# Swapped operands in the MLP up projections, and paired state products in the delta rule

**Trace summary.** The page is one execution under the profiler, slowest core; times in us unless marked ns, Lnnn a source line. Parts: engine busy times, 40 slices in busy tenths (PEclk is TensorE's granted clock), DMA queues, the critical chain, the costliest instruction groups (busy, mean ns, idle before and its releaser), DMA issues.

```text
span 2629.9 us, 28489 instructions
## 1 busy us (share of the span) xinstructions
PE 2609.3 (99%) x12292; PEld 2175.0 (83%) x12292; DVE 1448.2 (55%) x1249; ACT 1106.6 (42%) x966; POOL 40.7 (2%) x58
## 2 busy tenths in 40 slices
PE   9999999999999999999999999999999999999998
PEld 7888888888888888888888887887888888888887
DVE  5465555444455445668668796544554544455444
ACT  5444444433344334454235444533344433344433
POOL 0000000000000000001000000000000000000000
PEclk9999999999999999999999999999999999999999
DMA  8544655566555556665334465553655566555664
GB/s 293 191 154 145 202 183 192 177 193 195 194 185 186 186 189 191 227 189 161 111 118 139 124 186 185 178 160 112 190 194 192 184 186 193 197 185 187 184 195 137
DMA packets 121979, 471.54 MB, mean 179 GB/s; under 512 B 7328, under 2 KB 7968, under 8 KB 120704
## 3 DMA queue, kind: packets, MB, share of 16 engines
q1 hardware_dynamic: 119440, 456.62, 54.1%
q0 software_dynamic: 1856, 11.54, 1.2%
q10 hardware_dynamic: 560, 1.57, 0.2%
HBM read 465.51 MB, written 4.19 MB: 179 GB/s over the span
## 4 chain that ended last, share of the span: by engine, by line
PE 96%; DVE 3%; ACT 1%; issue 0%; DMA 0%; POOLq 0%; SPq 0%; POOL 0%; ACTq 0%; DVEq 0%
PE ps L672 29%; PE ps L673 29%; PE ps L676 29%; PE ps L908 1%; DVE conv_out L1895 1%; PE ps L724 1%; PE ps L636 1%; PE ps L794 1%; DVE weights_lo L1683 1%; PE ps L1157 1%; PE ps L1173 1%; PE ps L1077 0%; PE ps L1079 0%; PE ps L1005 0%; PE ps L875 0%; PE ps L866 0%
## 5 line engine op out<-in xcount | busy, mean ns | idle before, releaser
L1683 DVE TENSOR_TENSOR weights_lo<-weights_raw,weights_hi 128x2048 fp32r<-128x2048 f32 x431 | 987.0, 2291 | 961.2 <-ACT weights_hi L1241 961.2
L1241 ACT ACTIVATE weights_hi<-weights_raw 128x2048 fp32r<-128x2048 f32 x431 | 826.3, 1918 | 1156.8 <-PE ps L676 1156.4
L672 PE MATMUL ps<-weights_hi,stationary_hi 128*128 128x512 f32 x2432 | 959.2, 394 | 7.0 <-ACT stationary_hi L1584 2.6
L673 PE MATMUL ps<-weights_lo,stationary_hi 128*128 128x512 f32 x2432 | 948.2, 390 | 0.0
L676 PE MATMUL ps<-weights_hi,stationary_lo 128*128 128x512 f32 x2432 | 749.9, 390 | 0.0
L672 PEld LDWEIGHTS ps<-weights_hi,stationary_hi 128*128 128x128 f32 x2432 | 457.7, 188 | 104.4 <-issue 6.1
L676 PEld LDWEIGHTS ps<-weights_hi,stationary_lo 128*128 128x128 f32 x2432 | 457.1, 188 | 96.2
L673 PEld LDWEIGHTS ps<-weights_lo,stationary_hi 128*128 128x128 f32 x2432 | 457.7, 188 | 92.8 <-issue 0.7
L672 PE MATMUL ps<-weights_hi,hidden_hi 128*128 128x512 f32 x1016 | 395.7, 389 | 0.0
L673 PE MATMUL ps<-weights_lo,hidden_hi 128*128 128x512 f32 x1016 | 395.3, 389 | 0.0
L676 PE MATMUL ps<-weights_hi,hidden_lo 128*128 128x512 f32 x1016 | 312.9, 389 | 0.0
(11 more groups left out here) (313 smaller groups left out, 981.3 us busy)
## 6 DMA issues: line engine op xcount, KB each, us to landing
weights_raw<-in_w SPq DMA_DIRECT2D x128, 1024.0 KB, 5.4
weights_raw<-in_w_in SPq DMA_DIRECT2D x79, 1024.0 KB, 5.2
weights_raw<-in_w_up SPq DMA_DIRECT2D x64, 1024.0 KB, 5.0
weights_raw<-in_w_down SPq DMA_DIRECT2D x64, 1024.0 KB, 5.5
weights_raw<-in_w_out SPq DMA_DIRECT2D x32, 1024.0 KB, 5.5
weights_raw<-in_wk SPq DMA_DIRECT2D x16, 1024.0 KB, 5.6
weights_raw<-in_wv SPq DMA_DIRECT2D x16, 1024.0 KB, 5.5
weights_raw<-in_wq SPq DMA_DIRECT2D x16, 1024.0 KB, 5.5
```

What stands on the lines that cost most here:

```text
L672: pe.matmul(o, xh, WHI[:, slot, j, c * BANK:(c + 1) * BANK], start=first and j == 0, stop=False)
L673: pe.matmul(o, xh, WLO[:, low, j, c * BANK:(c + 1) * BANK], start=False, stop=False)
L1241: act.activation(WHI[:, s % NSPLIT], RAW[:, s % NRAW], ACT.Copy).then_inc(hi_ready, 1)
L1683: dve.tensor_tensor(WLO[:, s % NRAW], RAW[:, s % NRAW], WHI[:, s % NSPLIT].bitcast(F32), ALU.subtract).then_inc(lo_ready, 1)
```

**Timings so far.**

- time, median of 3 runs: 2633.43 us (2629.35 to 2633.47)
- the profiled execution: 2631.68 us
- its span in the profile: 2629.9 us
- TensorE matmul (PE) busy: 2609.3 us, 99% of the span
- TensorE weight load (PEld) busy: 2175.0 us, 83%
- VectorE (DVE) busy: 1448.2 us, 55%
- ScalarE (ACT) busy: 1106.6 us, 42%
- chain that ended last: PE 96%, DVE 3%, ACT 1%
- granted TensorE clock, mean: 0.998 of full speed
- DMA: 471.54 MB, mean 179 GB/s

**Computes.**

```python
def squared_relu_mlp(hn, w1, w2):              # hn (256, 2048), w1 (2048, 8192), w2 (8192, 2048)
    return jnp.square(jax.nn.relu(hn @ w1)) @ w2

def step(S, xs):                               # 8 heads, 4 chunks of 64 tokens, width 128
    q_c, k_c, u_c, w_c, attn_c, gl = xs
    v_new = u_c - jnp.einsum("bhcd,bhde->bhce", w_c, S)
    o = jnp.einsum("bhcd,bhde->bhce", q_c, S) + jnp.einsum("bhcs,bhse->bhce", attn_c, v_new)
    S = S * jnp.exp(gl)[..., None, None] + jnp.einsum("bhcd,bhce->bhde", k_c, v_new)
    return S, o
```

**Change tried.** In the up projections the operands change places: the 128x128 weight tile is stationary, and the activations move. The high and low parts of the activations now lie side by side in one tile `HX`, so that `WHI` meets both in one 512-column matmul, whose halves are added later, and `WLO` meets the high part in a 256-column matmul. They are issued four and four. The result comes out with the hidden width on the partitions, so `turn_hidden` goes. A pass has 512 columns of weights and four steps (eight passes a half, not four), with weight rows of 2 KB in the loads; the square of the norm's factor is applied when the down projection is added to the residual.

In the delta rule the two products with the state are issued in turn, head by head, into different halves of the partitions; the attention inside the chunks is computed once for each pair of chunks; the state's update is left out after the last chunk; one ScalarE instruction replaces eight, and the gate's factor moves to VectorE.

```diff
-        HHI = at("stationary_hi", [P, KT, T], 16, F32R)
-        HLO = at("stationary_lo", [P, KT, T], 32, F32R)
+        HX = at("stationary", [P, KT, 2, T], 16, F32R)
+        HHI, HLO = HX[:, :, 0, :], HX[:, :, 1, :]
...
+            def up_step(s, k, p, arriving=None):
...
+                def both(c, q):
+                    col = (q % 2) * BANK + c * P
+                    return pe.matmul(ps[:, 4 * group + c, :], WHI[:, slot, q // 2, col:col + P], HX[:, nq * k + q, :, :].rearrange("p a t -> p (a t)"), start=(k, q) == (0, 0), stop=False)
+
+                def low_part(c, q):
+                    col = (q % 2) * BANK + c * P
+                    return pe.matmul(ps[:, 4 * group + c, 0:T], WLO[:, low, q // 2, col:col + P], HX[:, nq * k + q, 0, :], start=False, stop=(k, q) == (UPS - 1, nq - 1))
+
+                if k < UPS - 1:
+                    for q in range(nq):
...
+                        for c in range(UPT):
...
+                            both(c, q)
+                        if q == 0:
+                            pe.wait_ge(lo_ready, s + 1)
+                        for c in range(UPT):
+                            mm = low_part(c, q)
...
-                    def turn_hidden(p):
...
-                                    last = pe.transpose(ps[:, g + b, (k % 2) * T + t * P:(k % 2) * T + (t + 1) * P],
-                                                        R[:, t, k * P:(k + 1) * P], IDENT)
...
+                    other = slice(CHUNK - r, P - r)
                     for h in range(HEADS):
-                        pe.matmul(ps[rows, 4 + h // 4, (h % 4) * P:(h % 4 + 1) * P], WT[:, h, t * P + r:t * P + r + CHUNK], ST[:, h, :], start=True, stop=True)
-                    for h in range(HEADS):
-                        last = pe.matmul(ps[rows, 6 + h // 4, (h % 4) * P:(h % 4 + 1) * P], QT2[:, h, t * P + r:t * P + r + CHUNK], ST[:, h, :], start=True, stop=True)
+                        tokens = slice(t * P + r, t * P + r + CHUNK)
+                        pe.matmul(ps[rows, 4 + h // 4, (h % 4) * P:(h % 4 + 1) * P], WT[:, h, tokens], ST[:, h, :], start=True, stop=True)
+                        last = pe.matmul(ps[other, 6 + h // 4, (h % 4) * P:(h % 4 + 1) * P], QT2[:, h, tokens], ST[:, h, :], start=True, stop=True)
...
-                    for h in range(HEADS):
-                        last = pe.matmul(ps[rows, 6 + h // 4, (h % 4) * P:(h % 4 + 1) * P], ATT[rows, t * HEADS + h, r:r + CHUNK], U[rows, t, h, :], start=True, stop=True)
...
+                    if r:
+                        for h in range(HEADS):
+                            last = pe.matmul(ps[:, 6 + h // 4, (h % 4) * P:(h % 4 + 1) * P], ATT[:, t * HEADS + h, :], U[:, t, h, :], start=True, stop=True)
...
+                            act.activation(UB[:, 2 * n:2 * n + 2, :], ps[:, g + 2 * n:g + 2 * n + 2, T:2 * T], ACT.Copy).then_inc(up_moved, 1)
...
+                            dve.tensor_tensor(UZ[:, 2 * n:2 * n + 2, :], ps[:, g + 2 * n:g + 2 * n + 2, 0:T], UB[:, 2 * n:2 * n + 2, :], ALU.add).then_inc(o, 1)
...
+                        dve.scalar_tensor_tensor(UZ[:], UZ[:], 0.0, UZ[:], ALU.max, ALU.mult).then_inc(up_squared, 1)
```

More of the change, by code:

```diff
@@ L29 @@
 AHEAD = 1
+UPS = 4
+UPT = BANK // P
 HEADS = 8
@@ L138, in build @@
         JUNK = at("squares_unused", [P, TT, D], A0 + 64)
+        MLP_JUNK = at("mlp_squares_unused", [P, TT, D], A0 + 48)
         AHI = at("hidden_hi", [P, HK, T], A0 + 0, F32R)
         ALO = at("hidden_lo", [P, HK, T], A0 + 32, F32R)
-        R = at("hidden", [P, TT, COLS], A0 + 64)
+        UB = at("up_second_part", [P, UPT, T], A0 + 64)
+        UZ = at("up", [P, UPT, T], A0 + 68)
         GB = at("final_gain", [P, D], A0 + 72)
@@ L281, in build @@
         ht_lo = sem("ht_lo")
-        relu_done = sem("relu_done")
-        r_turned = sem("r_turned")
+        up_moved = sem("up_moved")
+        up_squared = sem("up_squared")
         at_hi = sem("at_hi")
@@ L370, in build @@
         c_spread = sem("c_spread")
[L371 to L374, removed]
+        uw_done = sem("uw_done")
+        uw_ready = sem("uw_ready")
         state_ready = sem("state_ready")
@@ L379, in build @@
         qs_ready = sem("qs_ready")
-        vn_used = sem("vn_used")
+        state_done = sem("state_done")
+        attn_done = sem("attn_done")
         o_ready = sem("o_ready")
@@ L405, in build @@
         HALF_STEPS = 4 * PS + 2 * (HK // STEP)
-        HALF_PASSES = 6
+        UP_PASSES = HALF // BANK
+        HALF_PASSES = UP_PASSES + 2
         S_IN2, P_IN2 = S_MLP + 2 * HALF_STEPS, P_MLP + 2 * HALF_PASSES
@@ L445, in dw_tap, with blocks @@
             return VEC[:, 2 + k // 124, k % 124:k % 124 + 1]
-        def blocks(w):
-            return w.rearrange("(s j p) n -> s p j n", j=STEP, p=P)
+        def blocks(w, j=STEP):
+            return w.rearrange("(s j p) n -> s p j n", j=j, p=P)
         block = ctx.enter_context(nc.Block())
@@ L470, in load_x, with load_up @@
                 sp.dma_start(X[:, :, cols], x.rearrange("(t p) d -> p t d", p=P)[:, :, cols]).then_inc(x_landed[min(n, 2)], 16)
+            def load_up(s, src):
+                if s >= NRAW:
+                    sp.wait_ge(w_used, s - NRAW + 1)
+                dst = RAW[:, s % NRAW].rearrange("p j (h c) -> p (j h) c", c=BANK)
+                sp.dma_start(dst, src).then_inc(raw_landed[s % NRAW], 16)
             def load_mlp(s0, up, down):
@@ L475, in load_mlp @@
                     h0 = s0 + half * HALF_STEPS
[L476 to L479, removed]
+                    for p in range(UP_PASSES):
+                        c0 = half * HALF + p * BANK
+                        for k in range(UPS):
+                            load_up(h0 + p * UPS + k, blocks(up, KT // UPS)[k, :, :, c0:c0 + BANK])
                     for d in range(2):
@@ L582, in _ @@
             pool.memset(CIN31[:, :, 0:DW - 1], 0.0).then_inc(pad31_ready, 1)
-            pool.wait_ge(wt_done, 1)
+            pool.wait_ge(uw_done, 2)
             pool.wait_ge(exps_ready, 1)
@@ L710, in first_pass @@
                 gemm_pass(s0, p, during, h, src)
+            def up_step(s, k, p, arriving=None):
+                pe.wait_ge(hi_ready, s + 1)
+                slot, low, group = s % NSPLIT, s % NRAW, GROUPS[p]
+                before = [n for n in range(p) if GROUPS[n] == group]
+                nq = KT // UPS
+                def both(c, q):
[6 more added lines that the diff above has]
+                    for q in range(nq):
+                        if arriving is not None:
+                            stationary(arriving, nq * k + q + 1)
+                        for c in range(UPT):
+                            if k == 0 and q == 0 and c % 2 == 0:
+                                pe.wait_ge((out0, out1)[c // 2], before[-1] + 1)
+                            both(c, q)
[3 more added lines that the diff above has]
+                            mm = low_part(c, q)
+                else:
+                    for n in range(2):
+                        for q in range(nq):
+                            if arriving is not None and n == 0:
+                                stationary(arriving, nq * k + q + 1)
+                            for c in (2 * n, 2 * n + 1):
+                                both(c, q)
+                        if n == 0:
+                            pe.wait_ge(lo_ready, s + 1)
+                        for q in range(nq):
+                            for c in (2 * n, 2 * n + 1):
+                                mm = low_part(c, q)
+                        if n == 0:
+                            mm.then_inc(t0_done, 1)
+                mm.then_inc(w_used, 1)
             def mlp(m, s_m, p_m, h, while_last=None):
@@ L714, in mlp @@
                 for half in range(2):
-                    s0, p0, a0 = s_m + half * HALF_STEPS, p_m + half * HALF_PASSES, 32 * m + 16 * half
-                    def turn_hidden(p):
[L718 to L723, removed]
-                                    last = pe.transpose(ps[:, g + b, (k % 2) * T + t * P:(k % 2) * T + (t + 1) * P],
-                                                        R[:, t, k * P:(k + 1) * P], IDENT)
-                            last.then_inc(r_turned, 1)
@@ L728, in mlp @@
[L728 to L742, removed]
+                    s0, p0, a0 = s_m + half * HALF_STEPS, p_m + half * HALF_PASSES, 2 * UP_PASSES * m + UP_PASSES * half
@@ L743, in mlp @@
+                    for p in range(UP_PASSES):
+                        for k in range(UPS):
+                            if (half, p, k) == (0, 0, 1):
+                                left(p0 - 1)
+                                turn8(residual, 1, 1)
+                            up_step(s0 + p * UPS + k, k, p0 + p, h if (half, p) == (0, 0) else None)
                     for d in range(2):
                         n = HK // STEP
-                        pe.wait_ge(at_hi, a0 + 12 + 4 * d)
-                        pe.wait_ge(at_lo, a0 + 12 + 4 * d)
+                        if d == 0:
```

(133 more changed lines are left out.)

14 lines of the change are left out of this document (7 added, 7 removed).

**After the run.** Run time went down by 0.6%.

| | before | after |
|---|---|---|
| time, median | 2632.43 us (4 runs, 2629.35 to 2633.47) | 2616.30 us (4 runs, 2614.62 to 2617.84) |
| ratio after to before | | 0.994, 95% interval 0.9928 to 0.9951 |
| span of the profiled execution | 2629.9 us | 2613.8 us |
| PE busy | 2609.3 us, 99% | 2590.8 us, 99% |
| PEld busy | 2175.0 us, 83% | 2188.5 us, 84% |

The change makes the kernel 16.1 us faster, 0.6%, about half of the 33 us forecast. TensorE stays busy throughout, so the question is which stages its work became shorter in. The next table sets the stages side by side; a stage runs from the start of its first large matmul (one with a tile of streamed weights) to that of the next stage's, in each of the two traces, and the last one to the end of its last large matmul. The differences are of unrounded times.

A forecast was written before the change was run, and what follows sets the result against it. TensorE was taken to bound the kernel everywhere, busy 99% of the span. A loss of 8 us, less 30.5 for transposes and 10 for the delta rule, gave -32.5 us: forecast 2599 us, between 2580 and 2620.

The forecast's parts named there:

- the price of a pair of one 512-column and one 256-column matmul: Up projections: 0.343 us a pair against 0.339 us for the same columns before; 2048 pairs lose about 8 us.
- The 256s: Up projections: 256-column matmuls come every 0.117 us, read from a row with a stationary tile of only 16 columns.
- The 512s: Up projections: 512-column matmuls keep the pitch of 0.226 us that they had before the change.
- The transposes: MLP: the transposes of the hidden tiles go, saving 30.5 us.
- The delta rule: Delta rule: savings of 12 us in all, of which 10 us are counted because VectorE is fairly full there.
- The state products: Delta rule: two products of 7.8 us each, side by side, may overlap; half is taken, 4 us saved.
- The attention: Delta rule: 64 small attention products become 16, saving 5.9 us of 7.8.
- The state's last update: Delta rule: a quarter of the state updates goes, saving about 2 us.
- the 2 us set aside: Delta rule: VectorE is fairly full, so only 10 of the 12 us saved are counted.
- The few microseconds hoped for: Loosening the wait for the low part and rotating banks may give a few more microseconds.
- The way to a slower kernel that the prediction named: Up projections: 256-column matmuls each take their load's 0.188 us, adding 145 us, to 2744 us; chance of slower 0.10.

The follow-up runs named there:

- run 32: Not a follow-up run: "run" is a verb here; in the kernel before, TensorE had just executed 32 matmuls of two columns each, for 3.5 us.

**Why the forecast had the direction right and the size wrong.**

Main cause of the measured 16 us: the delta rule. With its part of the change alone the kernel took 2622.4 us against 2631.9, -9.5 us, and in the trace of the full change its stage is 11.4 us shorter. Another 7.0 us come from the down projections, in which four groups of sixteen hidden transposes no longer run. The up projections, from which most of the gain was expected, came out even: 721.4 us before, 721.8 after.

- **The step that failed: the price of a pair of one 512-column and one 256-column matmul** (a 512 and a 256 below). The prediction put it at 0.343 us against 0.339 us for one and a half 512s, a loss of 8 us over 2048 pairs. Measured, it is 0.350 us against 0.340, and the loss is about 21 us: a step of the up projections (1 MB of weights) takes 5.61 us, where a step without transposes took 5.44, in 128 steps. Twelve groups of transposes at 1.80 us (the two steps over which one spread took 7.11 and 5.57 us) gave 21.6 us; the pairs took them all. The 13 us that the forecast of the loss was short are most of the 17 us between forecast and result.
- **Which half of the pair was wrong.** The 256s were priced at 0.117 us and came every 0.118: right. The 512s were taken at the 0.226 us that they have among themselves, without a reason why narrow neighbours should leave them so; among the 256s they came every 0.2325 us, 6 ns more in 2048 places, 13 us.
- **Where the 21 us lie, read from long runs.** Narrow matmuls go there at 0.120 us and wide ones at 0.2267, so two narrow ones take 13 ns more than one wide one for the same columns: 6.6 ns a pair, 13.5 us, of which the forecast loss held about 8. A straight line through the two widths is 0.417 ns a column and 13 ns for each matmul, an estimate from two points. The Trainium skill's page "TensorE: Matmul & The Clock Gate", section "Wait — 56ns, not 53.3ns?", puts such a fixed cost of a matmul at about 2.5 ns; these float32r matmuls show 13, and the measurement decides. The rest is the change of width, which the prediction did not hold at all: the first five 512s behind a run of narrow ones are late, about 15 ns for each change there and back, some 7 us in all.
- **How it is shown that width is the cause.** With one in three of the up projections' matmuls split into two of 256 columns, and the operands still in their old places, the old kernel became 22.6 us slower, and four and four took 0.93 and 0.47 us, as in the changed one. With all matmuls of the up projections at 512 columns in the new operand order, they ran at 0.226 us. Sixteen and sixteen for four and four gave back 4.7 us, part of what changing width costs. That the narrow ones wait for their weight loads is unlikely: full loads of the same length came 0.112 us apart elsewhere in the old kernel, in plain float32. What inside the engine takes the 13 ns was not tried and stays open.
- **The transposes** were worth 30.5 us by their busy time and 28.8 us in the steps (16 groups of 1.80 us). That term was sound.
- **The delta rule** was forecast at 10 us and brought 11.4, which is in part luck: two terms were off in opposite directions. The state products overlap wholly, not by half: a chunk's sixteen products went from 3.64 to 1.90 us, 7.0 us in four chunks, not 4. The Trainium skill's page "TensorE: Matmul & The Clock Gate", section "Part 3: Packing small matmuls — row/col tiling", says that matmuls at different tile positions of the array run concurrently, with about 4 ns of issue for each; the trace agrees that they run at once, with starts 6 or 7 ns apart. The attention gave 3.8 us (7.8 to 4.0), not 5.9: the prediction took the 64 records of the trace for 64 products, but each product stands there as two, so 32 products became 16. The state's last update gave 2.1 us. VectorE took back 1.7 us, close to the 2 us set aside: the wait for it in the first step grew from 0.5 to 2.2 us.
- **The few microseconds hoped for** from looser waits and rotating banks did not come: TensorE's one listed wait in the old up projections was 0.2 us.
- **The way to a slower kernel that the prediction named**, loads of 0.188 us that do not hide behind a 256-column matmul, did not happen: the narrow ones hold 0.120 us in runs of sixteen with a full tile each.

**What to carry to other kernels.**

When operands are swapped to save transposes, count matmuls as well as columns: here 33% more matmuls for the same columns, at 13 ns for each one more and 15 ns for each change of width and back, cost 21 of the 28.8 us that the transposes had taken. Price a new instruction next to the neighbours that it will have, since a row from elsewhere shows its own pitch (0.117 us here, and it held) and not what it does to the ones behind it (0.226 us became 0.2325). Count products and not records of a trace, where one product can stand as two. Two small products that fill half the partitions each are worth issuing in turn, head by head, but here, on an engine that is always busy, 1.7 us of the time won showed as a longer wait for the engine that empties the accumulators.

**What the runs showed that was not expected.**

The granted clock fell to half in the second output projection. In the kernel before, TensorE had just run 32 matmuls of two columns each for 3.5 us; after the change it fell while the same 32 were running. TensorE's timeline there, for the kernel before and then for the changed one:

```profile
1607.19 3.64 PE L1102 MATMUL ps<-squares,conv_squares 128*128 128x2 f32 x32
```

```profile
1592.35 4.25 PE L1138 MATMUL ps<-squares,conv_squares 128*128 128x2 f32 x32
```

Busy time by stretch in the same order (us, busy us of PE, PEld, DVE, ACT and POOL with their counts, granted clock, DMA share, GB/s):

```profile
1610.70:1614.10 3.40, 3.40 (x10) 2.72 (x10) 0.64 (x3) 0.00 (x0) 0.72 (x1) 0.50 0.36 148
```

```profile
1595.20:1602.00 6.80, 6.80 (x20) 5.64 (x21) 0.64 (x3) 0.62 (x1) 0.72 (x1) 0.50 0.26 105
```

At the lower level, 1.2 GHz, the first of two such stretches is twice as long after the change, which is the +1.6 us of that stage. With the state products of the changed kernel one after the other it was the short one again, though the work of this stage was the same, so that work alone does not decide its length.

A second such place is the wait of TensorE for VectorE in the delta rule's stage. With the delta rule's part alone, with sixteen and sixteen for four and four, and with all matmuls of the up projections at 512 columns, a stretch of 3.4 us at half clock followed a wait of 2.3 us, and the stage was 9.8 us shorter than before; in the profiled execution of the full change none followed a wait of 2.2 us at the same place, and it was 11.4 us shorter. So some 1.6 of the 11.4 us go with the granted clock of that one execution and not with the change. What decides between the two was not tried.
